# RWKV preparation inside the projection, and the second output slab's low weights on VectorE

**Profiler page.** The page is one execution under the profiler, slowest core; times in us unless marked ns, Lnnn a source line. Parts: engine busy times, 40 slices in busy tenths (PEclk is TensorE's granted clock), DMA queues, the critical chain, the costliest instruction groups (busy, mean ns, idle before and its releaser), DMA issues.

```text
span 1820.6 us, 35980 instructions
## 1 busy us (share of the span) xinstructions
PE 1738.3 (95%) x15660; PEld 1655.8 (91%) x15660; DVE 821.6 (45%) x1663; ACT 531.9 (29%) x922; POOL 709.3 (39%) x291
## 2 busy tenths in 40 slices
PE   7989898989879998999999999999999999999998
PEld 6977686689667997999999999999999999999998
DVE  5251885324554435655510554443356445024531
ACT  5132664323321233322211222322132222112221
POOL 2200000023213104565543656655555656335641
PEclk9988999999889999999999999999999999999999
DMA  5430521332101002222223222322222222322123
GB/s 152 126 59 24 171 94 57 107 109 76 32 3 49 4 4 69 74 70 93 76 72 109 70 85 62 110 70 93 83 80 93 70 87 59 88 97 89 62 73 94
DMA packets 159420, 140.84 MB, mean 77 GB/s; under 512 B 16186, under 2 KB 154974, under 8 KB 158878
## 3 DMA queue, kind: packets, MB, share of 16 engines
q1 hardware_dynamic: 159262, 138.53, 25.1%
HBM read 132.62 MB, written 10.02 MB: 78 GB/s over the span
## 4 chain that ended last, share of the span: by engine, by line
PE 70%; DVE 1%; POOL 0%; issue 0%; ACT 0%
PE ps L310 60%; PE ps L2234 8%; PE ps L2668 1%; DVE mix_lo L3035 0%; PE ps L2424 0%; PE ps L2651 0%; PE ps L2656 0%; PE ps L500 0%; PE ps L2495 0%; PE ps L549 0%; PE ps L2660 0%; DVE group_norm L3026 0%; PE ps L497 0%; PE ps L498 0%; POOL p_diag L2760 0%
## 5 line engine op out<-in xcount | busy, mean ns | idle before, releaser
L271 POOL TENSOR_TENSOR w_lo<-w_raw,w_hi 128x2048 fp32r<-128x2048 f32 (+3 forms) x108 | 455.3, 4216 | 733.8 <-ACT w_hi L265 729.8
L310 PE MATMUL ps<-h_hi,w_hi 128*128 128x288 f32 x1792 | 384.8, 296 | 0.0
L310 PE MATMUL ps<-h_hi,w_lo 128*128 128x288 f32 x1792 | 384.4, 295 | 0.0
L310 PE MATMUL ps<-h_lo,w_hi 128*128 128x288 f32 x1792 | 384.1, 295 | 0.0
L265 ACT ACTIVATE w_hi<-w_raw 128x2048 fp32r<-128x2048 f32 (+3 forms) x108 | 188.4, 1744 | 479.8 <-PE ps L310 434.5
L310 PEld LDWEIGHTS ps<-h_hi,w_hi 128*128 128x128 f32 x1792 | 287.2, 188 | 0.3
L310 PEld LDWEIGHTS ps<-h_hi,w_lo 128*128 128x128 f32 x1792 | 287.1, 188 | 0.0
L310 PEld LDWEIGHTS ps<-h_lo,w_hi 128*128 128x128 f32 x1792 | 286.9, 188 | 0.0
L310 PE MATMUL ps<-g_hi,w_hi 128*128 128x288 f32 x704 | 151.5, 296 | 0.0
L310 PE MATMUL ps<-g_lo,w_hi 128*128 128x288 f32 x704 | 151.0, 295 | 0.0
L310 PE MATMUL ps<-g_hi,w_lo 128*128 128x288 f32 x704 | 151.0, 295 | 0.0
(11 more groups left out here) (514 smaller groups left out, 2973.0 us busy)
## 6 DMA issues: line engine op xcount, KB each, us to landing
w_raw<-in_ffn_up SPq DMA_DIRECT2D x44, 1024.0 KB, 5.0
w_raw<-in_ffn_down SPq DMA_DIRECT2D x16, 768.0 KB, 4.8
w_raw<-in_w_in_odd SPq DMA_DIRECT2D x12, 1024.0 KB, 5.1
w_raw<-in_ffn_down SPq DMA_DIRECT2D x16, 640.0 KB, 4.4
w_raw<-in_w_in_even SPq DMA_DIRECT2D x7, 1024.0 KB, 5.3
w_raw<-in_w_in_even SPq DMA_DIRECT2D x6, 872.0 KB, 8.2
BT<-rv SPq DMA_DIRECT2D x8, 520.0 KB, 3.9
seg<-in_cache_cmp_kv SPq DMA_DIRECT2D x32, 128.0 KB
```

The source lines that it names most:

```text
L271: pool.tensor_tensor(slab_view(wlo[slot], st), slab_view(raw[slot], st), slab_view(whi[slot], st).bitcast(F32), ALU.subtract).then_inc(w_l ...
L310: last = pe.matmul(ps[:, bank + 2 * j + half, 0:HT], w[slot][:, c:c + 128], x[:, xs + t, half * HT:(half + 1) * HT], start=(t == 0 and n = ...
```

**Old kernel.**

| what | before |
|---|---|
| median time | 1829.18 us |
| profiled execution: time, span | 1822.34 us, 1820.6 us |
| TensorE matmul busy | 1738.3 us (95%) |
| VectorE, ScalarE, GpSimd busy | 821.6, 531.9, 709.3 us |
| share of TensorE in the chain that ended last | 70% |
| projection tiles: window 380 to 484 us | TensorE matmul busy throughout |
| TensorE busy in 490-500, 500-510, 510-520, 520-530 us | 6.80, 8.11, 6.25, 6.34 us |
| granted TensorE clock there (share of full) | 0.50, 0.74, 0.83, 0.83 |
| TensorE busy, clock in 700-720 us | 14.74 of 20 us, 0.83 |
| one ScalarE exponential or scaling of 128 x 576 | 0.67 us |
| ScalarE table load, VectorE reciprocal of 8 x 576 | 1.28, 3.74 us |
| VectorE product of 128 x 576 | 0.75 us |

**Reference program.**

```python
def rms_norm(x, g):
    return x * lax.rsqrt(jnp.mean(x * x, axis=-1, keepdims=True) + RMS_EPS) * g

def rwkv_mix(z, z_prev, s0, li, P):
    shifted = jnp.concatenate([z_prev[:, None], z[:, :-1]], axis=1)
    zz = z + (shifted - z) * P['rwkv_mu'][li]
    r, k, v, zw, za, zg = jnp.split(zz, offs, axis=-1)
    w_log = -jax.nn.softplus(-(P['rwkv_w0'][li] + jnp.tanh(zw) @ P['rwkv_w2'][li])) - 0.5
    decay = jnp.exp(-jnp.exp(w_log))
    a = jax.nn.sigmoid(P['rwkv_a0'][li] + za @ P['rwkv_a2'][li])
    g = jax.nn.sigmoid(zg) @ P['rwkv_g2'][li]
    kk = hd(k * P['rwkv_kk'][li])
    kk = kk * lax.rsqrt(jnp.maximum(jnp.sum(kk * kk, axis=-1, keepdims=True), 1e-24))
    k_mod = hd(k * (1.0 + (a - 1.0) * P['rwkv_ka'][li]))

    def step(S, inp):
        r_t, w_t, k_t, v_t, kk_t, a_t = inp
        sa = jnp.einsum('bhij,bhj->bhi', S, -kk_t)
        S = S * w_t[:, :, None, :] + sa[..., None] * (kk_t * a_t)[:, :, None, :] + v_t[..., None] * k_t[:, :, None, :]
        return S, jnp.einsum('bhij,bhj->bhi', S, r_t)

    s_t, y = lax.scan(step, s0, xs)          # over the tokens
    y = group_norm(y) * ln_w + ln_b          # per head
    y = y + jnp.sum(r_h * k_mod * P['rwkv_rk'][li], axis=-1, keepdims=True) * v_h
    return y * g, s_t, z[:, -1]

# even layer: z = rms_norm(x) @ w_in_even, split into the attention's part and z_rwkv
# out = concatenate([nsa, rw]) @ w_out_even;  x = x + out
# then ConvFFN, an odd layer (short convolution), and its ConvFFN
```

**Change tried.** The block of preparation is dropped, and its work is issued inside the projection's block. ScalarE now writes a tile, scaled by one minus mu, straight from PSUM into zz, and VectorE adds mu times the shifted PSUM values; z_ext and z_diff are gone. A tile has two pairs of banks in place of three; banks 4 to 7 serve the side products (second factors, norm sums, norm spread, bonus sums), which TensorE issues between the k steps of the tiles. Scaling of the removal keys, the decay factor and the (a - 1) ka term go from VectorE to ScalarE, GpSimd's four products to VectorE. Only the transposes to token rows stay behind the tiles, in alternating bank groups. The constants of the recurrence are loaded when the last slab is done. In the output projection, the low part of slab 1 is subtracted by VectorE at the end of its list instead of by GpSimd, and GpSimd's next slab waits for it.

```diff
--- before.py
+++ after.py
@@ -394,6 +394,8 @@
                 for g in range(1, n + 2):
                     if g == 1 and ahead:
                         continue
+                    if g == 2 and ahead:
+                        pool.wait_ge(w_lo_ready, base_g + 2)
                     if g < n:
                         split_lo(pool, st, 0, g, 16)
                     elif g == n and follow(base_g + n):
...
             shT = r.take("shiftT", [128, NB, RT])
+            omu, omka = r.take("one_minus_mu", [128, RT]), r.take("omka", [128, 4])
             sh_rows = r.take("sh_rows", [NB * RT, 128])
+            hback_early = r.take("headback", [NH, 4, 128])
+            assert r.at <= R2 + 4 * 16 * CH
+            r = Region(R2 + 4 * 16 * CH)
+            rate_in = [r.take("decay_rate", [128, T]) for _ in range(4)]
             keep_seq = r.take("keep_seq", [128, T])
             lora2 = r.take("lora2", [128, 512])
             hsum_k = r.take("headsum_k", [128, 4, NH])
+            knorm = r.take("removal_norm", [NH, T])
+            k_squares = [at("k_squares", [128, T], F32, r.at - 4 * T), r.take("k_squares", [128, T])]
+            assert r.at <= R2 + 4 * CH * (52 + 36)
+            rate_sum = [mixf[:, 4 + c, :] for c in range(4)]
+            rate = [zz[:, ROW_B + c, :] for c in range(4)]
+            removal = [zz[:, ROW_A + c, :] for c in range(4)]
+            decay_inv = [zz[:, c, :] for c in range(4)]
+            k_rated = [zz[:, ROW_V + c, :] for c in range(4)]
 
             slots_at = nc.sbuf_base + (-nc.sbuf_base) % 64
             WHI0, WLO0 = slots_at + 2 * 4 * SLAB, slots_at + 4 * 4 * SLAB
             S0n = at("s0", [128, NB, 4, CH], F32, slots_at)
+            rw_in, sh_in, sh_t, sh_ev, st_in = (sem(x) for x in ("rw_in", "sh_in", "sh_t", "sh_ev", "st_in"))
 
             g_rw, g_last = st_rw["base"], st_rw["base"] + 6
...
+                    sp.dma_start(hback[:, :, :], k["headback"]).then_inc(k_in, 16)
+                    sp.dma_start(hsum[:, :, :], k["headsum"]).then_inc(k_in, 16)
+                    sp.dma_start(cmat[:, :], k["center"]).then_inc(k_in, 16)
                     sp.wait_ge(rw_in, 16)
                     sp.wait_ge(st_in, 16 * 2 * NB)
                     sp.wait_ge(k2_in, 112)
+                    sp.wait_ge(k_in, 80)
 
                 @block.scalar
                 def _(act):
                     def evacuate(i):
+
+                        n, j, kk, b = i // 2, i % 2, tile_of(i), 2 * (i % 2)
                         if j == 0:
                             act.wait_ge(first_done, n + 1)
                         else:
                             act.wait_ge(slab_done, st_rw["base"] + n + 1)
+                        if 6 <= i < 10:
+                            act.wait_ge(inv_used, i - 5)
+                        if i >= 10:
+                            act.wait_ge(bo_ps, i - 9)
+                        act.activation(halves(zz[:, kk, :]), ps[:, b:b + 2, 0:HT], ACT.Copy, scale=omu[:, kk:kk + 1])
+                        act.copy(zlast[:, :, kk:kk + 1], ps[:, b + 1, H1 - 1:HT:TS].rearrange("p (b o) -> p b o", o=1)).then_inc(scaled_ready, 1)
 
                     def sigmoids(n):
 
+                        c, b = n // 2, 4
                         act.wait_ge(wa_ps, n + 1)
...
+                        out, bias = (rate_in[c][:, :], V_W0 + c) if n % 2 == 0 else (rate[c], V_A0 + c)
+                        act.activation(halves(out), ps[:, b:b + 2, 0:HT], ACT.Sigmoid, bias=vec[:, bias:bias + 1]).then_inc(sig_ready, 1)
+
+                    def removals(c):
+
+                        act.wait_ge(tile_taken, 3 + c)
+                        if c >= 2:
+                            act.wait_ge(ss_ps, c - 1)
+                        K = zz[:, ROW_K + c, :]
+                        act.activation(removal[c], K, ACT.Copy, scale=vec[:, V_KK + c:V_KK + c + 1])
+                        act.activation(k_squares[c % 2][:, :], K, ACT.Square, scale=vec[:, V_KK + c:V_KK + c + 1]).then_inc(sq2_ready, 1)
+
+                    def rated(c):
+
+                        act.wait_ge(sig_ready, 2 * c + 2)
+                        act.activation(k_rated[c], rate[c], ACT.Identity, bias=omka[:, c:c + 1], scale=vec[:, V_KA + c:V_KA + c + 1]).then_inc(omk_ready, 1)
+
+                    def decays(c):
+
+                        act.wait_ge(cm_ready, c + 1)
+                        act.activation(decay_inv[c], rate_sum[c], ACT.Exp, scale=DECAY)
+                        act.activation(rate_sum[c], rate_sum[c], ACT.Exp, scale=-DECAY)
+                        act.activation(rate_in[c][:, :], rate_in[c][:, :], ACT.Exp, scale=-DECAY).then_inc(exp_ready, 1)
+
+                    def ends(c):
+                        act.copy(pend[:, c, 0:8], rate_sum[c][:, CH - 1:TP:CH])
+                        act.copy(pend[:, c, 8:16], rate_sum[c][:, TP + TS - 1:T:TS])
+
+                    def bonus_sum(c):
+
+                        act.wait_ge(bo_ps, c + 1)
+                        act.wait_ge(r_ready, c + 1)
+                        act.copy(halves(BV[:, 4 + c, :]), ps[:, 6:8, 0:HT]).then_inc(bo_sb, 1)
+
+                    def token_rows(c):
+
+                        act.wait_ge(tk_ps, c + 1)
+                        B = 4 - 4 * (c % 2)
+                        act.copy(TK[:, 16 + c:16 + 32:4, :], ps[:, B, :].rearrange("p (n d) -> p n d", n=8))
+                        act.copy(TK[:, 48 + c, :], ps[:, B + 1, 0:64])
+                        act.copy(Kt[:, 0:8, c, :], ps[:, B + 2, :].rearrange("p (n d) -> p n d", n=8))
+                        act.copy(Kt[:, 8, c, :], ps[:, B + 3, 0:64]).then_inc(tk_sb, 1)
+
+                    split_hi(act, *follow(g_rw + 1))
+                    act.wait_ge(sh_t, 1)
+                    act.copy(flat(shT[:, :, :]), ps[:, 6, 0:NB * RT]).then_inc(sh_ev, 1)
+                    act.wait_ge(vec_ready, 2)
+                    evacuate(0)
+                    act.wait_ge(tile_taken, 1)
+                    act.activation(zz[0:64, 12, :], zz[0:64, 12, :], ACT.Tanh).then_inc(act_lora, 1)
+                    evacuate(1)
+
+                    split_hi(act, *follow(g_rw + 2))
+                    sigmoids(0)
+                    sigmoids(1)
+                    act.wait_ge(tile_taken, 2)
+                    act.activation(zz[:, 13, :], zz[:, 13, :], ACT.Sigmoid)
+                    sigmoids(2)
+                    evacuate(2)
+                    sigmoids(3)
+                    removals(0)
+                    sigmoids(4)
+                    sigmoids(5)
+                    evacuate(3)
+                    sigmoids(6)
+                    removals(1)
+
+                    sigmoids(7)
+                    split_hi(act, *follow(g_rw + 3))
+                    rated(0)
+                    rated(1)
+                    evacuate(4)
+                    removals(2)
+                    decays(0)
+                    decays(1)
+                    rated(2)
+                    rated(3)
+                    decays(2)
+                    evacuate(5)
+                    removals(3)
+                    decays(3)
+
+                    split_hi(act, *follow(g_rw + 4))
+                    act.wait_ge(exp_ready, 4)
+                    for c in range(4):
+                        ends(c)
+                    act.wait_ge(ss_m, 1)
+                    act.activation(knorm[:, :], knorm[:, :], ACT.Sqrt).then_inc(ss_std, 1)
+                    evacuate(6)
+                    evacuate(7)
+
+                    split_hi(act, *follow(g_rw + 5))
+                    for c in range(4):
+                        evacuate(8 + c)
+                        if c == 2:
+                            split_hi(act, *follow(g_rw + 6))
+                        bonus_sum(c)
+                    split_hi(act, *follow(g_rw + 7))
+                    evacuate(12)
+                    evacuate(13)
+                    act.wait_ge(a_ready, 4)
+                    for c in range(4):
+                        token_rows(c)
 
                 @block.gpsimd
                 def _(pool):
...
@@ -2118,14 +2224,66 @@
 
                 @block.tensor
...
                 def _(pe):
+                    def second_factor(n):
+
+                        c, part, b = n // 2, slice(64 * (n % 2), 64 * (n % 2) + 64), 4
+                        if n == 0:
+                            pe.wait_ge(k2_in, 112)
+                            pe.wait_ge(act_lora, 1)
+                            pe.wait_ge(sh_ev, 1)
+                        if n >= 1:
+                            pe.wait_ge(sig_ready, n)
+                        for half in range(2):
+                            last = pe.matmul(ps[:, b + half, 0:HT], lora2[part, 128 * c:128 * c + 128], zz[part, 12, half * HT:(half + 1) * HT], start=True, stop=True)
+                        last.then_inc(wa_ps, 1)
+
+                    def norm_sum(c):
+                        pe.wait_ge(sq2_ready, c + 1)
+                        for half in range(2):
```

(200 more changed lines are left out.)

176 lines of the change are left out of this document (8 added, 168 removed).

**Effect.** The kernel now needs 0.75% less time.

The changed kernel took 1811.23 us (median of 7 runs, 1808.32 to 1820.91) against 1829.18 us before (7 runs, 1819.86 to 1835.34). The ratio is 0.9925, 95% interval 0.9896 to 0.9953, which is 13.7 us of 1829.18 (8.6 to 19.0). The profiled execution took 1809.26 us, its span is 1807.4 us.

The account below looks back on a forecast made before the run. TensorE, busy 95% of the span, was taken to set the end. Gains of 11 us from preparation, 1.5 from clock and 6.5 at the output sum to 19 us, taking 1829.2 to 1810 us, range 1796 to 1824.

Parts of the forecast that it names:

- The larger chance, 0.52: Whole kernel: chance 0.52 of faster by over 1%, against 0.43 within 1% and 0.05 slower by over 1%.
- Only the transposes stay between projection and recurrence: Between last projection product and recurrence: the 42 us gap keeps only transposes, VectorE's last tile and 2.2 us, so 13 us.
- Eight side products: Inside the projection: bonus sums and norm spreads move between the tiles, eight at 1.24 us each, adding 10 us.
- Some 8 us of stalls: In the projection: two bank pairs instead of three and in-order waits for side results cost TensorE an estimated 8 us.
- ScalarE's long list: Between evacuations of tiles 4 and 5: thirteen 0.67 us passes and a 1.3 us table load delay the fourth norm sum.
- the reciprocal: In the projection: the first norm spread was expected to wait behind a reciprocal of 3.7 us.
- The clock gives 1.5 us: In the emptied stretch before the recurrence: granted clock was 0.50 to 0.83, so about 1.5 us more gained.
- 12.5 were forecast: Preparation between projection and recurrence: 11 us gained after side products and stalls, plus about 1.5 us from the clock.
- The output part gives 6.5 us: At the output projection's start: moving low weights to VectorE saves about 4.5 us of wait and 2 us of lower clock.

**Why the prediction was right, and where its steps were not.**

The time was forecast at 1810 us (1796 to 1824) and measured at 1811.23. The forecast gain was 19 us and the measured one 13.7 (8.6 to 19.0), so that the time was met to 1.2 us partly by luck: the gain was some 5 us too large, and the kernel before lay high in the runs that it was counted from (median 1829.18, later 1824.57 over 23 runs). The larger chance, 0.52, had gone to a gain of over 1%; 0.75% falls within 1%, which had 0.43, though the interval reaches 1.04%.

The main cause of the gain is two shortenings of TensorE's chain. The preparation block between projection and recurrence went under the projection: with that part alone the kernel took 0.9962 of the time before (0.9944 to 0.9981), 6.9 us less. And the output projection no longer waits 5.3 us for a VectorE pass that GpSimd's low weights held off: with that part alone it took 0.9964 (0.9948 to 0.9980), 6.6 us less. Both together gave 0.9929 and 0.9925 in two sets of runs, the sum of the two. How the gain is divided in the kernel with both parts is less even in its traces: of the 13.2 and 12.4 us by which the spans of its two profiles are shorter than that of the kernel before, 7.0 and 9.0 lie in the preparation, 1.7 and 1.9 in the stretch from the recurrence to output slab 1, and the rest, 4.4 and 1.4, in scatter ahead of the projection and in the work behind.

- Only the transposes stay between projection and recurrence, 13 us of 42: right, 11.4 us in all five profiles of kernels with the new block and no idle put in.
- Eight side products (norm spreads and bonus sums) add 10 us to the projection: right, spreads of 1.23 us and bonus sums of 1.13 to 1.24 make some 9.4.
- Some 8 us of stalls, from the order of side products and from two pairs of banks in place of three: the sum held, half of its cause did not. TensorE waited 10.8 us there in one profile of the changed kernel and 7.8 in the other, but the order accounts for only 4.2: that is all that stayed (3.2 for the squares behind ScalarE's long list, 1.0 for a sigmoid) when GpSimd's low weights of two slabs were left out. The first spread waited 0.2 us at most for the reciprocal, and no wait for banks shows. The other 3.6 to 6.6 us came from VectorE passes held at 4.4 to 5.1 us while GpSimd subtracted the low weights of a slab. The forecast saw this hold at the output, where the profile of the kernel before shows it, and did not ask where the moved passes would meet the same GpSimd work. With one of these subtractions held back the preparation stretch took 136.8 us instead of 139.8 and 141.8; the whole time did not show it (1811.02 against 1810.45 us).
- The clock gives 1.5 us: mis-sized, and with the wrong sign; this is the step that failed. What the emptied stretch could give back is already in its 11.4 us, and the sum had no term for a lower clock inside the projection. The projection grew by 21.5 us in one profile of the changed kernel and 23.5 in the other; without 9.4 for the side products and 7.8 or 10.8 of waits, 4.3 and 3.3 us are left. Counted from the starts of the product pairs (0.27 us apart at the full clock, 0.48 at the low one), some 3.4 us of it in either profile are products at the low clock in mid-projection. Another 0.9 are the four norm sums, which cost 4.2 us in a row before and 1.27 each now that they stand singly, and in the profile with 3.3 us left, the low clock at the projection's start cost 0.7 us less than before. In the kernel before, the clock was low only in the projection's first microseconds and 1.00 from 400 to 480 us:

```profile
380.00:400.00 20.00, 20.00 (x144) 20.00 (x144) 3.88 (x10) 5.15 (x16) 8.83 (x2) 0.94 0.42 127
420.00:440.00 20.00, 20.00 (x134) 18.02 (x133) 8.30 (x18) 8.86 (x19) 4.58 (x1) 1.00 0.21 69
440.00:460.00 20.00, 20.00 (x137) 18.49 (x137) 6.53 (x13) 7.45 (x15) 8.09 (x2) 1.00 0.16 53
```

TensorE busy is the second number, the clock the one ahead of the last two. In the changed kernel it fell again behind one of the waits, in the profile with 10.8 us of waits behind the 4.6 us for VectorE:

```profile
455.00:460.00 5.00, 2.03 (x5) 1.51 (x5) 4.78 (x10) 0.00 (x0) 0.00 (x0) 0.60 0.65 210
460.00:465.00 5.00, 5.00 (x27) 4.72 (x26) 1.07 (x4) 1.34 (x3) 0.00 (x0) 0.72 0.00 0
```

and in the other behind the 3.2 us for the squares, which had left it at 1.00 in the first:

```profile
440.00:445.00 5.00, 4.41 (x14) 2.77 (x15) 2.21 (x4) 5.00 (x14) 0.86 (x1) 0.50 0.00 0
```

So the preparation gave 7.0 and 9.0 us in the traces where 12.5 were forecast (30.5 from the gap, less 23.5 or 21.5).

- The output part gives 6.5 us, 4.5 of the wait and 2 of clock: right for the part alone. The wait went from 5.26 to 0.97 us, and VectorE's low weights took 2.28 us and were ready 3.7 us before slab 1. Alone in the kernel before, the part measured 6.6 us, and its trace shows 6.2 (from the recurrence to output slab 1, 191.6 us became 185.4): 4.3 of the wait and 1.9 behind it, where the 24 product pairs ran at the full clock (6.5 us for 8.4). In the kernel with both parts the 2 us of clock are missing: the stretch took 189.7 to 189.9 us in its two profiles. The pairs behind the wait took 9.0 us, at the low clock, and the stretch up to the wait took 179.7 and 179.9 us instead of 178.0, as a stretch at the low clock lay 12 to 20 us into the recurrence. These are windows of one of the two (the recurrence starts at 515.13):

```profile
523.13:527.13 4.00, 3.48 (x120) 3.51 (x121) 0.42 (x1) 0.74 (x2) 0.00 (x0) 1.00 0.02 4
527.13:531.13 4.00, 4.00 (x52) 3.39 (x49) 0.00 (x0) 0.59 (x1) 0.00 (x0) 0.57 0.02 4
531.13:535.13 4.00, 4.00 (x51) 2.96 (x51) 0.42 (x1) 1.28 (x2) 0.79 (x1) 0.58 0.00 0
```

With the output part alone (the recurrence starts at 529.57) the clock was low only at its start:

```profile
529.57:533.57 4.00, 4.00 (x86) 4.00 (x88) 0.68 (x2) 0.58 (x1) 0.00 (x0) 0.59 0.03 8
541.57:545.57 4.00, 4.00 (x102) 3.76 (x100) 0.00 (x0) 0.58 (x1) 0.00 (x0) 1.00 0.01 4
545.57:549.57 4.00, 4.00 (x59) 3.14 (x58) 0.42 (x1) 1.93 (x4) 2.32 (x3) 1.00 0.00 0
```

What places these drops of the clock stays open. Idle TensorE ahead of the recurrence is not shown to be it: with 19.3 us of it added, in one run, the stretch took 189.8 us. The new block by itself is not it either: with it and GpSimd's subtraction put back, the stretch up to the wait took 178.6 us, with the clock low at its start. The Trainium skill, page "TensorE: Matmul & The Clock Gate", section "Part 1: The HAM clock gate", says that the gate's activity window runs freely, so that equal work can get its full clock at different points. Equal work took 189.8 us here with both parts and 187.3 with two slabs' low weights left out, which would fit; that four of the five profiles of kernels with both parts lie within 0.3 us of each other speaks for something more regular, and no run here isolates it.

**What to carry to other kernels.**

Work moved under another stage brings its own conflicts along: before moving VectorE passes with two SBUF operands under a stage, look where GpSimd's long passes lie in it, as one overlap turned 0.75 us into 5.1 and made TensorE wait 4.6. Side products issued in order between the tiles cost more than their length when their inputs come late: behind the waits the clock can fall too (some 3.4 us here beside 8 to 11 us of waits). And a single long pass taken from GpSimd at the place where VectorE feeds TensorE was worth as much (6.6 us) as emptying a whole block (6.9 us), each measured alone.

**What the runs showed of the hardware that was not expected.**

- A VectorE pass as small as 128 x 8 is held as long as a large one: with the output part undone, the pass for the samples' first tokens, 0.23 us elsewhere, took 4.11 us under GpSimd's w_lo pass.

```profile
455.53 4.11 DVE L2337 SCALAR_TENSOR_TENSOR zz<-shiftT,vec,zz 128x8 f32<-128x8 f32 x1
...
455.04 4.57 POOL L271 TENSOR_TENSOR w_lo<-w_raw,w_hi 128x2048 fp32r<-128x2048 f32 x1 [6.18 <-ACT w_hi L265]
```

- Which pass is hit changes from execution to execution of one program (5.13 us on one product at 450.04 in one profile of the changed kernel, 4.43 us on another at 456.97 in the next), and with it TensorE's wait, 4.6 or 1.8 us.
- GpSimd takes 4.6 us for low weights of 128 x 2048, VectorE 2.28.
- A wait of TensorE of one length did not always cost clock: behind 3.2 us for the squares the granted clock stayed at 1.00 in one profile of the changed kernel and was 0.50 in the other.
